# A two-layer hybrid decoder trunk: x and memory handed over feature-major, without transposes on TensorE

## The edit

The host hands over `x` and `mem` as [feature in tile, tile, token]. They are loaded straight into `xT` and `xkT`, and the two halves are made from there in SBUF. The transposes, the diagonal and the squares on ScalarE are gone; GpSimd squares and adds the blocks of memory and then of x into `acc`, and TensorE sums `acc` over the partitions by the same `stats` that later stages use. The wait for memory's sum stays behind the second quarter of chunk 1, and VectorE's use of it moves from chunk 0's slot to chunk 1's. The second load of memory goes to `xkT`, behind the scores of the last head, instead of `xv`. The conversion of x moves into the slot of chunk 3.

```diff
 def load_memory(p):
-    sp.dma_start(xv[:, :, cols], mem_v[:, :, cols]).then_inc(mem_in[p], 16)
+    sp.dma_start(xkT[:, KP * p:KP * (p + 1), :], mem[:, KP * p:KP * (p + 1), :]).then_inc(mem_in[p], 16)
...
-    sp.dma_start(x_nat[:, :, cols], x_v[:, :, cols]).then_inc(x_in, 16)
+    sp.dma_start(xT[:, KP * p:KP * (p + 1), :], x[:, KP * p:KP * (p + 1), :]).then_inc(x_in, 16)
...
-sp.wait_ge(s["xa_pv"], 2 * XA_HEADS)
+sp.wait_ge(s["xa_scores"], XA_HEADS)
 for p in range(NP):
     load_memory(p)
...
-pe.wait_ge(ident_in, 32)
-mem_quarter(0)
-for p in range(NP):
-    if p + 1 < NP:
-        mem_quarter(p + 1)
-    piece(0, 0, p, ypair, "T", (ypair_ready, 0))
+chunk(0, 0, ypair, "T", (ypair_ready, 0))
 chunk(1, 1, ypair, "T", hooks=((1, lambda: (
     pe.wait_ge(const_in, 16),
-    spread_sums(1, (ypair_ready, 8)))),))
-chunk(2, 0, ypair, "T", hooks=((3, lambda: (
-    pe.wait_ge(x_in, 64),
-    pe.wait_ge(s["rs_raw"], 1),
-    transposes(x_nat, range(0, 4), lambda b: None, None))),))
-chunk(3, 1, ypair, "T", hooks=((3, lambda: transposes(x_nat, range(4, 8), lambda b: None, (xpair_ready, 0))),))
-kv(C_KV0, first=2)
+    stats(1, columns=True))),))
+kv(C_KV0, first=1)
...
-    chunk(c, c % 2, xpair, "T", hooks=((3, lambda: spread_sums(2, (xpair_ready, 8))),) if c == C_POOL else ())
+        chunk(c, 0, xpair, "T", (xpair_ready, 0), ((3, lambda: stats(2, columns=True)),))
...
-out_stage(C_OX0, (ypair_ready, 16), heads=0, last_hooks=tuple((p, mem1_quarter(p)) for p in range(NP)))
+out_stage(C_OX0, (ypair_ready, 16), heads=0)
...
+def features_hi(dst, src, gain, p):                      # ScalarE
+    for k in range(KP * p, KP * (p + 1)):
+        last = fn(dst[:, k, 0, :], src[:, k, :], ACT.Copy, scale=prm(gain, k, 1))
+    last.then_inc(s["in_hi"], 1)
...
 for p in range(NP):
-    transposed_mem("mem0", 0, range(2 * p, 2 * p + 2))
+    act.wait_ge(mem_in[p], 16)
+    features_hi(ypair, xkT, "mem0", p)
     split_hi(0, p)
-slot(0, ((1, lambda: squares(0, xv, mem_ss)), (3, lambda: rs_root(1, mrs))))
+slot(0)
...
+slot(1, ((0, lambda: rs_root(1, mrs)),))
+slot(2)
+slot(3, tuple((p, x_hi(p)) for p in range(NP)))
...
+def features_lo(dst, src, gain, p, hi0, done):           # VectorE
+    dve.wait_ge(s["in_hi"], hi0 + p + 1)
+    for k in range(KP * p, KP * (p + 1)):
+        last = v.scalar_tensor_tensor(dst[:, k, 1, :], src[:, k, :], prm(gain, k, 1),
+                                      dst[:, k, 0, :].bitcast(F32), ALU.mult, ALU.subtract)
+    last.then_inc(done, 2)
...
-slot(0, ((1, lambda: diagonal(1, mem_ss)), (3, lambda: rs_step(1, mrs, mem_ss)), (3, keys(0, 0, 0))))
-slot(1, ((END, keys(0, 0, 1)),))
+slot(0)
+slot(1, ((0, lambda: rs_step(1, mrs)), (0, keys(0, 0, 0)), (END, keys(0, 0, 1))))
+slot(2, ((END, keys(0, 1, 0)),))
+slot(3, tuple((p, x_lo(p)) for p in range(NP)) + ((END, keys(0, 1, 1)),))
...
+def input_squares(src, n, landed):                       # GpSimd
+    zero_acc(n)
+    for b in range(KT // 2):
+        landed(b)
+        done = n * KT // 2 + b + 1
+        blk = src[:, 2 * b:2 * b + 2, :]
+        g.tensor_tensor(sq[:], blk, blk, ALU.mult).then_inc(s["in_sq"], 1)
+        pool.wait_ge(s["in_sq"], done)
+        g.tensor_tensor(acc[:], acc[:], sq[:], ALU.add).then_inc(s["in_added"], 1)
+        pool.wait_ge(s["in_added"], done)
+    g.tensor_tensor(acc[:, 0, :], acc[:, 0, :], acc[:, 1, :], ALU.add).then_inc(s["acc_ready"], 1)
+
+input_squares(xkT, 0, lambda b: pool.wait_ge(mem_in[b // 2], 16))
+input_squares(xT, 1, lambda b: pool.wait_ge(x_in, 64))
...
+def features_first(v):                                   # host
+    return np.ascontiguousarray(v[0].reshape(S, KT, P).transpose(2, 1, 0))
```

More of the change, by code:

```diff
@@ L129, in build @@
         mrs_col2 = mrs[:, S:S + 2].unsqueeze(2).to_broadcast([P, 2, S])
-        mem_ss, x_ss = small[:, 0:2], small[:, 2:4]
-        diag = sq[:, :, 0:P]
         eps = small[:, 10:11]
@@ L135, in build @@
         lb_t0, lb_t1 = small[:, 32:40], small[:, 40:48]
-        x_nat, junk = view(0, 2, D), view(4096, D)
         pool_u, pool_cs = view(0, 8, S), view(2048, 8, PAD + S)
@@ L150, in build @@
         sb_l, sb_sp, sb_a = view(2048, 2, 3 * P), view(2816, 2, 3 * P), view(3584, 2, 3 * P)
-        ident_in, const_in, x_in, pool_in, out_done = (sem(n) for n in ("ident_in", "const_in", "x_in", "pool_in", "out_done"))
+        par_in, const_in, x_in, pool_in, out_done = (sem(n) for n in ("par_in", "const_in", "x_in", "pool_in", "out_done"))
         mem_in = [sem(f"mem_in{p}") for p in range(NP)]
@@ L161, in build @@
         ypair_ready = sem("ypair_ready")
-        names = """squares_done diag_ready tr_done tr_hi xt_done eps_ready acc_ready acc_zero stats_done rs_raw rs_root rs_ready mem_keys mem_values
+        names = """in_sq in_added in_hi xt_done eps_ready acc_ready acc_zero stats_done rs_raw rs_root rs_ready mem_keys mem_values
             lb_a lb_b lb_c lb_d lb_ready prod_ready cs_ready diff_ready diff_scaled mixed_ready pool_g pool_sig_ready pool_gs pool_mm pool_y
@@ L193, in plain @@
                         load_chunk(it * 2 + (c0 + j), w, it * (2 * CH) + j * CH)
-            mem_v = mem[0].rearrange("(r p) d -> p r d", p=P)
-            o, n = CONSTS["ident"]
-            assert o == 0
             def load_memory(p):
-                cols = slice(p * D // NP, (p + 1) * D // NP)
-                sp.dma_start(xv[:, :, cols], mem_v[:, :, cols]).then_inc(mem_in[p], 16)
+                sp.dma_start(xkT[:, KP * p:KP * (p + 1), :], mem[:, KP * p:KP * (p + 1), :]).then_inc(mem_in[p], 16)
             def load_piece(c, p, w, col):
@@ L209, in _ @@
                 load_piece(0, p, W_kv[0], 0)
-            sp.dma_start(cst[:, n:], consts[:, n:]).then_inc(const_in, 16)
+            sp.dma_start(cst[:], consts).then_inc(const_in, 16)
             load_chunk(1, W_kv[0], CH)
-            x_v = x[0].rearrange("(r p) d -> p r d", p=P)
             for p in range(NP):
-                cols = slice(p * D // NP, (p + 1) * D // NP)
                 load_piece(2, p, W_kv[0], 2 * CH)
-                sp.dma_start(x_nat[:, :, cols], x_v[:, :, cols]).then_inc(x_in, 16)
+                sp.dma_start(xT[:, KP * p:KP * (p + 1), :], x[:, KP * p:KP * (p + 1), :]).then_inc(x_in, 16)
             load_chunk(3, W_kv[0], 3 * CH)
             plain(C_KV0, W_kv[0], 16, first=2)
-            sp.wait_ge(s["squares_done"], 4)
-            sp.wait_ge(s["tr_done"], 16)
             sp.dma_start(pool_inv, inv_count).then_inc(pool_in, 16)
@@ L274, in chunk @@
                             work()
[L276 to L296, removed]
             def stats(n, columns=False):
                 pe.wait_ge(s["acc_ready"], n)
+                if n > 1:
+                    pe.wait_ge(s["rs_raw"], n - 1)
                 bank = ps[:, 7, :]
@@ L314, in kv, with out_stage @@
                         chunk(it * 2 + (c0 + j), j, ypair, "N")
-            def out_stage(c0, ready, heads=None, hooks=(), last_hooks=()):
+            def out_stage(c0, ready, heads=None, hooks=()):
                 if heads is None:
@@ L321, in out_stage @@
                 chunk(c0 + 1, 1, ypair, "T")
-                with pe.Fori(1, 3 if last_hooks else 4, 1) as it:
+                with pe.Fori(1, 4, 1) as it:
                     for j in range(2):
                         chunk(it * 2 + (c0 + j), j, ypair, "T")
-                if last_hooks:
-                    chunk(c0 + 6, 0, ypair, "T")
-                    chunk(c0 + 7, 1, ypair, "T", hooks=last_hooks)
             def attend(base, h, c, operand, ready, at):
@@ L373, in _ @@
             pe.nop().then_inc(piece_done, 4)
-            pe.wait_ge(ident_in, 32)
-            def mem_quarter(p):
-                transposes(xv, range(2 * p, 2 * p + 2), lambda b: pe.wait_ge(mem_in[b // 2], 16), (ypair_ready, 0))
-            mem_quarter(0)
-            for p in range(NP):
-                if p + 1 < NP:
-                    mem_quarter(p + 1)
-                piece(0, 0, p, ypair, "T", (ypair_ready, 0))
+            chunk(0, 0, ypair, "T", (ypair_ready, 0))
             chunk(1, 1, ypair, "T", hooks=((1, lambda: (
                 pe.wait_ge(const_in, 16),
-                spread_sums(1, (ypair_ready, 8)))),))
-            chunk(2, 0, ypair, "T", hooks=((3, lambda: (
-                pe.wait_ge(x_in, 64),
-                pe.wait_ge(s["rs_raw"], 1),
-                transposes(x_nat, range(0, 4), lambda b: None, None))),))
-            chunk(3, 1, ypair, "T", hooks=((3, lambda: transposes(x_nat, range(4, 8), lambda b: None, (xpair_ready, 0))),))
-            kv(C_KV0, first=2)
+                stats(1, columns=True))),))
+            kv(C_KV0, first=1)
             for c in range(C_POOL, C_GATE):
-                chunk(c, c % 2, xpair, "T", hooks=((3, lambda: spread_sums(2, (xpair_ready, 8))),) if c == C_POOL else ())
+                if c == C_POOL:
+                    chunk(c, 0, xpair, "T", (xpair_ready, 0), ((3, lambda: stats(2, columns=True)),))
+                else:
```

(93 more changed lines are left out.)

## What the kernel has to compute

```python
def rms_norm(x, g):
    return x * lax.rsqrt(jnp.mean(x * x, axis=-1, keepdims=True) + EPS) * g

for l in range(2):
    h = rms_norm(x, norm_mix_g[l])
    if l % 2 == 0:
        u = h @ w_in_even[0]            # six parts: pooling mixer, HGRN2, gates
        x = x + jnp.concatenate([y_a, y_b], axis=-1) @ w_out_even[0]
    else:
        u = h @ w_in_odd[0]             # q, k, v, gate of stick-breaking attention
        x = x + (att * jax.nn.silu(gate)) @ w_out_odd[0]
    hx = rms_norm(x, norm_xa_g[l])
    hm = rms_norm(mem, norm_mem_g[l])   # keys and values from hm @ wkv
    x = x + cross_attention(hx, hm, xa_wq[l], xa_wkv[l], xa_wo[l])
return rms_norm(x, final_norm_g)
```

## Baseline

| | before |
|---|---|
| time, median of 3 (lowest to highest) | 1681.69 us (1679.0 to 1684.34) |
| the profiled execution | 1680.44 us, span 1678.6 us |
| TensorE busy | 1658.4 us, 99% of the span |
| VectorE busy | 1116.5 us, 67% |
| ScalarE busy | 785.7 us, 47% |
| GpSimd busy | 183.0 us, 11% |
| chain that ended last | TensorE 98% |
| low half of a weight quarter, VectorE L812 | 544 times, mean 1296 ns |
| high half of a weight quarter, ScalarE L565 | 544 times, mean 1059 ns |
| granted TensorE clock | 0.999 |

### Its profile

The page is one execution under the profiler, slowest core; times in us unless marked ns, Lnnn a source line. Parts: engine busy times, 40 slices in busy tenths (PEclk is TensorE's granted clock), DMA queues, the critical chain, the costliest instruction groups (busy, mean ns, idle before and its releaser), DMA issues.

```text
span 1678.6 us, 26890 instructions
## 1 busy us (share of the span) xinstructions
PE 1658.4 (99%) x9806; PEld 1454.0 (87%) x9806; DVE 1116.5 (67%) x1188; ACT 785.7 (47%) x924; POOL 183.0 (11%) x126
## 2 busy tenths in 40 slices
PE   8999999999999999999999999999999999999998
PEld 6888888888888888888888888888888888888887
DVE  6765697777776675667755666656666667666564
ACT  6633444455554444435433345554554554444332
POOL 0000041000003410034100000000000003400143
PEclk9999999999999999999999999999999999999999
DMA  8666655555555554457566665555555555554353
GB/s 286 186 187 190 223 173 181 171 168 165 168 171 166 186 180 141 142 166 229 175 195 190 188 187 170 166 167 183 175 167 176 173 169 188 183 162 150 126 188 112
DMA packets 292741, 296.66 MB, mean 177 GB/s; under 512 B 9040, under 2 KB 288848, under 8 KB 292688
## 3 DMA queue, kind: packets, MB, share of 16 engines
q1 hardware_dynamic: 292400, 295.80, 55.7%
q10 hardware_dynamic: 288, 0.14, 0.0%
HBM read 293.81 MB, written 2.10 MB: 176 GB/s over the span
## 4 chain that ended last, share of the span: by engine, by line
PE 98%; DVE 1%; DMA 0%; ACT 0%; issue 0%; SPq 0%; DVEq 0%; ACTq 0%
PE ps L263 60%; PE ps L265 30%; PE ps L339 2%; PE ps L357 1%; PE ps L285 1%; DMA xv<-mem 0%; PE ps L504 0%; PE ps L495 0%; PE ps L514 0%; PE ps L405 0%; PE ps L428 0%; PE ps L348 0%; PE ps L460 0%; PE ps L455 0%; DVE wpair L812 0%; PE ps L506 0%
## 5 line engine op out<-in xcount | busy, mean ns | idle before, releaser
L812 DVE TENSOR_TENSOR wpair<-raw,wpair 128x1024 fp32r<-128x1024 f32 x544 | 699.5, 1296 | 349.0 <-ACT wpair L565 345.3
L565 ACT ACTIVATE wpair<-raw 128x1024 fp32r<-128x1024 f32 x544 | 574.1, 1059 | 731.3 <-PE ps L265 720.4
L263 PE MATMUL ps<-xpair,wpair 128*128 128x512 f32 x1920 | 679.6, 398 | 0.0
L263 PE MATMUL ps<-ypair,wpair 128*128 128x512 f32 x1536 | 538.1, 395 | 5.8 <-DVE ypair L900 3.0
L265 PE MATMUL ps<-xpair,wpair 128*128 128x256 f32 x1920 | 535.6, 279 | 0.0
L263 PEld LDWEIGHTS ps<-xpair,wpair 128*128 128x128 f32 x1920 | 360.4, 188 | 84.5 <-issue 0.6
L265 PE MATMUL ps<-ypair,wpair 128*128 128x256 f32 x1536 | 428.7, 279 | 0.0
L265 PEld LDWEIGHTS ps<-xpair,wpair 128*128 128x128 f32 x1920 | 361.7, 188 | 0.3
L263 PEld LDWEIGHTS ps<-ypair,wpair 128*128 128x128 f32 x1536 | 288.2, 188 | 72.6 <-issue 6.7
L265 PEld LDWEIGHTS ps<-ypair,wpair 128*128 128x128 f32 x1536 | 290.0, 189 | 0.1
L263 PE MATMUL ps<-wpair,ypair 128*128 128x512 f32 x512 | 179.3, 395 | 0.0
(11 more groups left out here) (183 smaller groups left out, 911.1 us busy)
## 6 DMA issues: line engine op xcount, KB each, us to landing
raw<-xa_wkv SPq DMA_DIRECT2D x128, 512.0 KB, 4.2
raw<-w_in_odd SPq DMA_DIRECT2D x128, 512.0 KB, 3.9
raw<-w_in_even SPq DMA_DIRECT2D x96, 512.0 KB, 3.5
raw<-xa_wq SPq DMA_DIRECT2D x64, 512.0 KB, 3.6
raw<-xa_wo SPq DMA_DIRECT2D x64, 512.0 KB, 3.6
raw<-w_out_even SPq DMA_DIRECT2D x32, 512.0 KB, 3.8
raw<-w_out_odd SPq DMA_DIRECT2D x32, 512.0 KB, 4.3
xv<-mem SPq DMA_DIRECT2D x8, 512.0 KB, 6.9
```

The costliest lines, as they stand in the source:

```text
L263: mm(bank, still[:, k, 0, tile], move[:, k].rearrange("p h n -> p (h n)"), start=(k == 0), stop=False)
L565: fn(wpair[:, KP * p:KP * (p + 1), 0, :], raw[:, p], ACT.Copy).then_inc(hi_ready, 1)
L812: v.tensor_tensor(wpair[:, kp, 1, :], raw[:, p], wpair[:, kp, 0, :].bitcast(F32), ALU.subtract).then_inc(lo_ready, 1)
```

## Forecast, written ahead of the run

TensorE was taken to bound the kernel, busy 99% of the span. The terms 3.8 + 3.8 + 1.8 - 0.4 gave 9.0 us off 1681.7, so 1673 us, 8 in 10 between 1669 and 1679.

## On the chip

The edit cost 0.82% of the run time.

| | before | after |
|---|---|---|
| time, median of 6 runs each (lowest to highest) | 1682.16 us (1679.0 to 1686.3) | 1698.21 us (1691.53 to 1700.22) |
| ratio, 95% interval | | 1.0082, 1.0067 to 1.0096 |
| span of the profiled execution | 1678.6 us | 1698.3 us |

The account below looks back on a forecast made before the run.

Parts of the forecast that it names:

- the price of a quarter of the first weight chunk on VectorE: In the start, a quarter costs VectorE 1.65 us for memory's low half and about 1.3 us for the weights.
- GpSimd's sum in time: In the start, GpSimd's eight squares and adds of memory, 2.85 us each, from about 5 us, end at 29.5 us.
- The prediction's way to a slower kernel: GpSimd needs 4.8 us per block, memory's sum is ready near 45 us, TensorE stands 16 us; chance of slower 0.06.
- The start: TensorE gets to memory's sum at 28.6 us, 2.8 us earlier, then stands about 1 us for GpSimd; 1.8 us gained.
- x's transposes: Between weight chunks, 32 transposes of x leave TensorE, gaining 3.8 us; x's squares end about 55 us, before chunk 16.
- Memory's second load: Between weight chunks, its 32 transposes leave TensorE, worth as much as those of x: 3.8 us.
- The sums with columns: TensorE's sums with columns cost about 0.2 us more, twice: 0.4 us in total.

## Afterwards

### Why the prediction was wrong

The main cause: GpSimd's squares of memory and x run while VectorE makes low halves (what is left of a value behind its rounded high half) from two inputs in SBUF, and VectorE is held up; TensorE then waits for VectorE. With the squares alone left out, the changed kernel took 1676.4 us instead of 1698.2. The step that failed is the price of a quarter of the first weight chunk on VectorE (the weights come in chunks 0 to 135, of four quarters each). The prediction took 1.65 us for four low halves of memory from the trace before, where one input came from PSUM, and about 1.3 us for one of the weights, and carried both over to a start in which all these inputs lie in SBUF and GpSimd works. They took 4.6 to 5.3 us and 2.1 to 2.3 us. Measured, one low half of memory takes:

| input of the low half | GpSimd rests | GpSimd works |
|---|---|---|
| PSUM | 476 ns (before) | 475 ns (before, with as much GpSimd work added) |
| SBUF | 479 ns (after, squares left out) | 1294 ns (after, 5 to 29 us) |

Neither half of the change makes the kernel measurably slower alone: with such GpSimd work added to the kernel before the time was 1681.3 us against 1680.7 (ratio 0.9993 to 1.0016), and with the squares left out of the changed kernel it was 1676.4 us. Together they give 1698.2 us. The Trainium skill, in "SBUF — State Buffer", section "SBUF: two separate sides", says that an operation of VectorE with two SBUF inputs and one of GpSimd that reads SBUF exclude each other for a whole instruction. By that rule the table would come out so, and the trace agrees: only the lower right cell moved, from 479 to 1294 ns.

Point by point:

- **GpSimd's sum in time.** Forecast at 29.5 us, it was ready at 29.3 us. The prediction's way to a slower kernel was a GpSimd slowed by VectorE to 4.8 us for a block, with a time of about 1687 us (its own terms add up to 1687.7). The contention was there, but in the start with the other victim: GpSimd took 2.78 us for a block of memory, forecast 2.85, and VectorE paid. Over x's blocks GpSimd was slowed as well, to 3.5 us, and nothing waited for it.
- **The start.** Forecast: TensorE reaches memory's sum at 28.6 us, 2.8 us earlier than before. It came at 42.9 us, 11.5 us later; with the squares left out, at 29.0 us. So the forecast of the start holds but for VectorE's price beside a working GpSimd. VectorE needed about 7.2 us for a quarter of chunk 0 instead of 2.95, and TensorE, waiting for it, ran part of the time at its lower clock: with idle products put where memory's transposes had been, the granted clock from 30 to 40 us was 1.00 instead of 0.75, and the sum came 2.2 us earlier. That share is a consequence of the waits.
- **x's transposes.** The 3.8 us left TensorE as forecast, but x's squares met x's conversion, and three waits of 4.0 us stood there instead. The prediction let x's squares end at 55 us; they began at 49.6 us, when x had landed, and ended at 78.4, over the conversion from 69 us on. With the squares held back until x was converted, nothing waited there, and from memory's sum to chunk 5 the kernel took 4.0 us less.
- **Memory's second load.** Leaving out its transposes was forecast to give 3.8 us and gave about 1 us: the changed kernel was 16.1 us late against the kernel before ahead of this load, and 15.1 us late behind it. The prediction had named no cost here at all, but GpSimd works in the output stage too, with or without the change. The last four low halves of memory, 1.66 us out of PSUM before, took 4.83 us beside it, and TensorE waited 2.15 us. This wait also stands in the kernel without the squares (2.1 us), where the products behind it took 0.63 us instead of 0.40 for another 3 us; that is one likely reason that it reached 1676 and not the 1673 us forecast. No run took it away alone.
- **The sums with columns.** TensorE's new sums over the partitions, which also give columns, were put at 0.2 us more each, without a row. From memory's sum to the next product TensorE took 0.79 us instead of 0.36, so 0.43 us: too small to matter here.

The trace before held the warning. In weight chunks 16 to 20, where GpSimd works on the pooling, the groups of VectorE between 219 and 260 us show the same low half of a weight quarter that takes 1.22 us elsewhere:

```profile
L812 DVE TENSOR_TENSOR wpair<-raw,wpair 128x1024 fp32r<-128x1024 f32 x16 | 30.1, 1936 | 0.0
L831 DVE TENSOR_REDUCE tmp<-ps 128x512 f32<-128x1024 f32 x4 | 4.8, 1211 | 0.0
```

The one with two SBUF inputs is at 1.94 us there, the one that reads PSUM at its usual 1.21. In the page's mean of 1296 ns over 544 of them this can't be seen.

What stays open: of the 19.7 us between the two profiled executions, 13.1 us are there at chunk 5 and are explained above; memory's second load gives back 1.0. The remaining 7.6 us come in stretches (about chunks 16 to 20, 41 to 48 and 64 to 87) in which a chunk takes 11.31 us instead of 11.09 on the same instructions and at a granted clock of 1.00. Such stretches are in every trace, that of before too (chunks 6 to 15), at places that change with the run. No run shows what makes them. They may also be why single executions of the changed kernel lie between 1691.5 and 1700.2 us; only one of these has a trace.

### What to carry to other kernels

Before work goes to an idle GpSimd, ask what VectorE does at that time and where its operands lie: in SBUF and SBUF, a row taken beside a resting GpSimd doesn't price it. A transpose into PSUM can be worth its time on TensorE because it keeps VectorE's operands out of that contention. If work of GpSimd must go somewhere, put it where VectorE has slack: holding x's squares back, with nothing else changed, took 4.0 us off the stretch from memory's sum to chunk 5 in the traces (the median fell from 1698.2 to 1690.5 us, with single executions that overlap).

### What the runs showed of the hardware that was not expected

- How the two engines share the damage goes by what meets. Beside each other in the start, one low half of 128x256 took 1294 ns instead of 479 (2.7 times), one of 128x1024 2.1 to 2.3 us instead of 1.22, while GpSimd's square of 128x512 had a mean of 1196 ns against 1.04 us for the first, which ran before VectorE began. Over x's blocks, which for the most part met low halves of 128x1024, the squares had a mean of 1601 ns: there both engines lost. Four low halves took 5.3 us, about 1.3 us each, which is the length of one operation of GpSimd: it looks as if each had to wait for one, so that VectorE pays most where its operations are many and short. That last reading is from these durations alone.
- An evacuation out of PSUM (128x1024 reduced to 128x512) took 1.21 us beside GpSimd as without it.
